# Letting each operation of a hybrid decoder layer carry its own last wait

## What was changed

`Waits` gets a second method, `on`, which puts the wait on the operation itself rather than into an instruction ahead of it; it too is left out when the value has been waited for before. In most functions of all four engines one wait, the one that usually comes last, is moved onto the operation by it; the others remain separate instructions, in front. In loops over heads or chunks only the first operation carries the wait, since the later ones find the value already met. The waits for a free PSUM bank, done by `take`, are now either on the first matmul or done by `room` and `wait_ge`. The queue of the DMA issues (SyncE) is unchanged, and so is the order of the operations on every engine.

```diff
     def wait_ge(self, sem, value):
-        if value > self.met.get(sem, 0):
+        if sem is not None and value > self.met.get(sem, 0):
             self.met[sem] = value
             self.e.wait_ge(sem, value)
+
+    def on(self, op, sem, value):
+
+        if sem is not None and value > self.met.get(sem, 0):
+            self.met[sem] = value
+            op._wait_ge(sem, value)
+        return op
...
-            def take(bank):
-                if bank in freed:
-                    w.wait_ge(*freed[bank])
+            def room(bank):
+
+                return freed.get(bank, (None, 0))
...
                     for c in range(8):
-                        mm = e.matmul(banks[bk][:, bl * 256:(bl + 1) * 256], w_in_sb[:, c, col:col + 128], hT[r % 2][:, c, :],
-                                      start=(c == 0), stop=(c == 7))
+                        mm = w.on(e.matmul(banks[bk][:, bl * 256:(bl + 1) * 256], w_in_sb[:, c, col:col + 128], hT[r % 2][:, c, :],
+                                           start=(c == 0), stop=(c == 7)), *room(bk))
...
             def ZA(r, bp):
-                w.wait_ge(t_ZA, 2 * r + bp + 1)
                 if r == 1:
                     w.wait_ge(a_cast, ACT_ALL)
                     w.wait_ge(v_cast, DVE_ALL)
                 if r >= 2:
                     w.wait_ge(v_mixA, yo(TILES[r - 2][1]) + 1)
-                e.activation(half(sza[r % 2], 256, bp), psum((G_ZA, r, bp)), AF.Silu).then_inc(a_ZA, 1)
+                w.on(e.activation(half(sza[r % 2], 256, bp), psum((G_ZA, r, bp)), AF.Silu), t_ZA, 2 * r + bp + 1).then_inc(a_ZA, 1)
...
                 y = yo(i)
-                w.wait_ge(t_out, 2 * y + hf + 1)
                 w.wait_ge(d_xres[y % 3], 16 * (y // 3 + 1))
                 o = xres[y % 3][:, 512 * hf:512 * hf + 512]
-                e.tensor_tensor(o, banks[bank_of[("out", i, hf)]][:], o, ALU.add).then_inc(v_res, 1)
+                w.on(e.tensor_tensor(o, banks[bank_of[("out", i, hf)]][:], o, ALU.add), t_out, 2 * y + hf + 1).then_inc(v_res, 1)
...
                 y = yo(i)
-                w.wait_ge(v_rsf, y + 1)
-                e.tensor_tensor(rsf[y % 2][:], rsf[y % 2][:], mhalf[:, 0:1], ALU.pow).then_inc(g_rsf, 1)
+                w.on(e.tensor_tensor(rsf[y % 2][:], rsf[y % 2][:], mhalf[:, 0:1], ALU.pow), v_rsf, y + 1).then_inc(g_rsf, 1)
```

More of the change, by code:

```diff
@@ L286, in proj_bank @@
                 bank_of[key] = bk
-                take(bk)
                 return bk
@@ L296, in prepare @@
                     bk = proj_bank(key)
+                    w.on(e.matmul(banks[bk][:], ones1[:], row, start=True, stop=False), *room(bk))
                     freed[bk] = (read, 1)
-                    e.matmul(banks[bk][:], ones1[:], row, start=True, stop=False)
                     for h in range(4):
@@ L337, in feat_sample @@
                     for c in range(8):
-                        mm = e.matmul(banks[bk][:, hs(b)], w_in_sb[:, c, col:col + 128], hTS[:, c, :], start=(c == 0), stop=(c == 7))
+                        mm = w.on(e.matmul(banks[bk][:, hs(b)], w_in_sb[:, c, col:col + 128], hTS[:, c, :], start=(c == 0), stop=(c == 7)), *room(bk))
                 mm.then_inc(full, 1)
@@ L347, in rows @@
                 for c in range(8):
-                    mm = e.matmul(banks[bk][:], src[:, c, :], w_in_sb[:, c, 512 * g:512 * g + 512], start=(c == 0), stop=(c == 7))
+                    mm = w.on(e.matmul(banks[bk][:], src[:, c, :], w_in_sb[:, c, 512 * g:512 * g + 512], start=(c == 0), stop=(c == 7)), *room(bk))
                 mm.then_inc(full, 1)
@@ L353, in scores_of @@
                 for h in range(4):
-                    e.matmul(banks[SC][0:64, hs(h)], Kv[:, h, t0:t0 + 64], Qv[:, h, t0:t0 + 128], start=True, stop=True)
+                    w.on(e.matmul(banks[SC][0:64, hs(h)], Kv[:, h, t0:t0 + 64], Qv[:, h, t0:t0 + 128], start=True, stop=True), *room(SC))
                     mm = e.matmul(banks[SC][64:128, 128 * h + 64:128 * h + 128], Kv[:, h, t0 + 64:t0 + 128],
@@ L365, in scores @@
                 r, t0 = i // 2, 128 * (i % 2)
-                take(SC)
                 w.wait_ge(g_Q, r + 1)
@@ L370, in scores @@
                 freed[SC] = (v_sTm, i + 1)
-                take(TB)
                 w.wait_ge(g_Kh, r + 1)
@@ L376, in scores_sample @@
             def scores_sample():
-                take(SC)
                 w.wait_ge(g_QS, 1)
-                w.wait_ge(g_KS, 1)
                 for h in range(4):
-                    mm = e.matmul(banks[SC][:, hs(h)], KtS[:, h, :], QtS[:, h, :], start=True, stop=True)
+                    mm = w.on(e.matmul(banks[SC][:, hs(h)], KtS[:, h, :], QtS[:, h, :], start=True, stop=True), g_KS, 1)
                 mm.then_inc(t_scS, 1)
                 freed[SC] = (v_sTmS, 1)
-                take(TB)
                 w.wait_ge(g_KhS, 1)
@@ L391, in o_u @@
                 t0 = 128 * (i % 2)
-                take(OB)
+                w.wait_ge(*room(OB))
                 w.wait_ge(v_Spb, i + 1)
-                w.wait_ge(v_sTm, i + 1)
                 w.wait_ge(v_I, xo(i) + 1)
                 for h in range(4):
-                    e.matmul(banks[OB][:, hs(h)], Qv[:, h, t0:t0 + 128], Spb[i % 2][:, hs(h)], start=True, stop=False)
+                    w.on(e.matmul(banks[OB][:, hs(h)], Qv[:, h, t0:t0 + 128], Spb[i % 2][:, hs(h)], start=True, stop=False), v_sTm, i + 1)
                     mm = e.matmul(banks[OB][:, hs(h)], sTm[i % 2][:, hs(h)], Vt[i % 4][:, hs(h)], start=False, stop=True)
@@ L400, in o_u @@
                 freed[OB] = (v_on, yo(i) + 1)
-                take(UB)
-                w.wait_ge(v_KhT, i + 1)
+                w.wait_ge(*room(UB))
                 for h in range(4):
-                    mm = e.matmul(banks[UB][:, hs(h)], KhT[i % 2][:, hs(h)], Vt[i % 4][:, hs(h)], start=True, stop=True)
+                    mm = w.on(e.matmul(banks[UB][:, hs(h)], KhT[i % 2][:, hs(h)], Vt[i % 4][:, hs(h)], start=True, stop=True), v_KhT, i + 1)
                 mm.then_inc(t_u, 1)
@@ L416, in state @@
                 for h in range(4):
-                    mm = e.matmul(banks[bk][:, 8 * h:8 * h + 8], s0b[q % 2][:, hs(h)], QtS[:, h, 8 * q:8 * q + 8], start=True, stop=True)
+                    mm = w.on(e.matmul(banks[bk][:, 8 * h:8 * h + 8], s0b[q % 2][:, hs(h)], QtS[:, h, 8 * q:8 * q + 8], start=True, stop=True), *room(bk))
                 mm.then_inc(t_q, 1)
@@ L423, in state @@
                 for h in range(4):
-                    mm = e.matmul(banks[bk][:, hs(h)], KhTm[q % 2][:, hs(h)], VtS[:, hs(h)], start=True, stop=True)
+                    mm = w.on(e.matmul(banks[bk][:, hs(h)], KhTm[q % 2][:, hs(h)], VtS[:, hs(h)], start=True, stop=True), *room(bk))
                 mm.then_inc(t_uq, 1)
@@ L446, in mix @@
                 Wb, vh_ = (WbdTb, vhatS) if i == SI else (WcTb, vhat[i % 4])
-                take(SC)
                 w.wait_ge(a_vhat, xo(i) + 1)
                 for h in range(4):
-                    mm = e.matmul(banks[SC][:, hs(h)], vh_[:, hs(h)], Wb[:, hs(h)], start=True, stop=True)
+                    mm = w.on(e.matmul(banks[SC][:, hs(h)], vh_[:, hs(h)], Wb[:, hs(h)], start=True, stop=True), *room(SC))
                 mm.then_inc(t_m, 1)
@@ L456, in onT @@
                     return
-                take(TB)
-                w.wait_ge(v_on, yo(i) + 1)
+                w.wait_ge(*room(TB))
                 for h in range(4):
-                    mm = e.transpose(onT_ps[:, hs(h)], on[yo(i) % 2][:, hs(h)], idb[:])
+                    mm = w.on(e.transpose(onT_ps[:, hs(h)], on[yo(i) % 2][:, hs(h)], idb[:]), v_on, yo(i) + 1)
                 mm.then_inc(t_onT, 1)
@@ L467, in out @@
                 bk = proj_bank(("out", i, hf))
-                w.wait_ge(v_mixA, yo(i) + 1)
-                w.wait_ge(g_mixB, yo(i) + 1)
+                w.wait_ge(*room(bk))
                 w.wait_ge(a_cast, ACT_ALL)
                 w.wait_ge(v_cast, DVE_ALL)
+                w.wait_ge(v_mixA, yo(i) + 1)
                 for c in range(8):
-                    mm = e.matmul(banks[bk][:], mixT[yo(i) % 2][:, c, :], w_out_sb[:, c, 512 * hf:512 * hf + 512], start=(c == 0), stop=(c == 7))
+                    mm = w.on(e.matmul(banks[bk][:], mixT[yo(i) % 2][:, c, :], w_out_sb[:, c, 512 * hf:512 * hf + 512], start=(c == 0), stop=(c == 7)),
+                              g_mixB, yo(i) + 1)
                 mm.then_inc(t_out, 1)
@@ L535, in cast @@
                         g = W_ORDER[gi]
-                        w.wait_ge(d_par, 16)
-                        e.activation(w_in_sb[:, c, 512 * g:512 * g + 512], wst[k % NSLOT], AF.Copy, scale=ngc[:, c:c + 1]).then_inc(a_cast, 1)
+                        w.on(e.activation(w_in_sb[:, c, 512 * g:512 * g + 512], wst[k % NSLOT], AF.Copy, scale=ngc[:, c:c + 1]), d_par, 16).then_inc(a_cast, 1)
                     else:
                         hf = gi - 7
-                        w.wait_ge(d_par, 16)
                         gain = ghn[:, c:c + 1] if c < 4 else 1.0
```

(37 more changed lines are left out.)

209 lines of the change are left out of this document (69 added, 140 removed).

## The program it belongs to

```python
h = _rms_norm(x, norm_g)
proj = jnp.einsum('bld,de->ble', h, w_in)
q, f, i, z_a, u, v, z_b = jnp.split(proj, splits, axis=-1)
qf = jax.nn.silu(q)
forget = lbr + (1.0 - lbr) * jax.nn.sigmoid(f)
logf = jnp.log(forget)
k = 1.0 - forget
o_a, s_new = _hgrn2_chunked(qf, logf, k, i, s0)   # S_t = diag(f_t) S_{t-1} + k_t v_t^T, o_t = S_t^T q_t
o_a = _rms_norm(o_a, hgrn_norm_g) * jax.nn.silu(z_a)
u = jax.nn.gelu(u)
v_n = _layer_norm(jax.nn.gelu(v), sgu_ln_g, sgu_ln_b)
sgu = u * _chunk_spatial_mix(v_n, w_s, b_s)       # causal mix of positions in chunks of 128
o_b = sgu * jax.nn.silu(z_b)
mixed = jnp.concatenate([o_a, o_b], axis=-1)
out = x + jnp.einsum('ble,ed->bld', mixed, w_out)
y = _rms_norm(out, final_norm_g)
```

## Baseline

| what | before |
|---|---|
| time, median of 3 runs | 391.6 us (389.21 to 393.89) |
| span of the profiled execution, slowest core (core 7) | 389.6 us |
| spans of the 8 cores in it | 382.6 to 389.6 us |
| TensorE (PE) busy | 331.9 us, 85% |
| VectorE (DVE) busy | 269.7 us, 69% |
| ScalarE (ACT) busy | 261.6 us, 67% |
| GpSimd (POOL) busy | 212.2 us, 54% |
| mean granted TensorE clock of core 7, as a part of full speed | 0.962 |
| chain of waits: PE, ACT, DVE, issue, POOL, DMA | 46%, 13%, 12%, 11%, 8%, 7% |

### Its profile

The page is one execution under the profiler, slowest core; times in us unless marked ns, Lnnn a source line. Parts: engine busy times, 40 slices in busy tenths (PEclk is TensorE's granted clock), DMA queues, the critical chain, the costliest instruction groups (busy, mean ns, idle before and its releaser), DMA issues.

```text
span 389.6 us, 8982 instructions; the slowest of 8 cores (382.6 to 389.6 us)
## 1 busy us (share of the span) xinstructions
PE 331.9 (85%) x2808; PEld 235.4 (60%) x2808; DVE 269.7 (69%) x591; ACT 261.6 (67%) x519; POOL 212.2 (54%) x188
## 2 busy tenths in 40 slices
PE   0286398989899899999999999999899999979980
PEld 0165287634676687578657865677648765735840
DVE  0327597769654999679967996667378648775853
ACT  3339969856554697579766976587648983783832
POOL 2512480044272548644865485718982777566773
PEclk9999599989699999999999999999999999989997
DMA  7988999997342536351625153400640043300243
GB/s 198 294 267 217 315 269 259 298 246 218 111 135 83 172 101 215 84 190 56 217 84 190 54 191 108 164 2 3 216 162 3 18 146 108 110 2 1 87 163 129
DMA packets 36913, 57.31 MB, mean 147 GB/s; under 512 B 2818, under 2 KB 20098, under 8 KB 36868
## 3 DMA queue, kind: packets, MB, share of 16 engines
q1 hardware_dynamic: 36868, 56.76, 46.6%
HBM read 42.85 MB, written 13.89 MB: 146 GB/s over the span
## 4 chain that ended last, share of the span: by engine, by line
PE 46%; ACT 13%; DVE 12%; issue 11%; POOL 8%; DMA 7%; SPq 1%; POOLq 0%; DVEq 0%; ACTq 0%
PE bank L326 19%; PE bank L473 11%; PE bank L348 8%; DMA gu<-w_out 3%; DMA idf<-c_idf 3%; ACT Tt L570 2%; DVE Spb L910 2%; ACT L570 2%; DVE t1all L972 2%; PE bank L311 2%; POOL xres L1153 1%; ACT L597 1%; DMA xin<-xp 1%; SPq L1198 1%; ACT on L677 1%
## 5 line engine op out<-in xcount | busy, mean ns | idle before, releaser
L326 PE MATMUL bank<-hT,w_in_sb 128*128 128x256 bf16 x1280 | 152.7, 278 | 8.1 <-DVE w_in_sb L783 6.1
L326 PEld LDWEIGHTS bank<-hT,w_in_sb 128*128 128x128 bf16 x1280 | 125.5, 100 | 27.0 <-issue 9.6
L473 PE MATMUL bank<-w_out_sb,mixT 128*128 128x512 bf16 x272 | 63.0, 385 | 4.4 <-POOL mixT L1182 3.0
L348 PE MATMUL bank<-w_in_sb,hT 128*128 128x512 bf16 x256 | 59.7, 382 | 0.4 <-DVE hT L798 0.3
L473 PEld LDWEIGHTS bank<-w_out_sb,mixT 128*128 128x128 bf16 x272 | 26.5, 99 | 35.3 <-issue 6.4
L1153 POOL TENSOR_TENSOR xres<-xres,gf_bc 128x1024 f32<-128x1024 f32 (+1 forms) x17 | 38.1, 2242 | 13.0 <-ACT xres L725 13.0
L348 PEld LDWEIGHTS bank<-w_in_sb,hT 128*128 128x128 bf16 x256 | 24.3, 99 | 27.9 <-issue 3.5
L1182 POOL TENSOR_TENSOR mixT<-t1all,gu 128x512 bf16<-128x512 bf16 x16 | 20.5, 1281 | 29.9 <-DVE t1all L972 29.6
L996 DVE TENSOR_TENSOR xres<-bank,xres 128x512 f32<-128x512 f32 x34 | 23.1, 685 | 15.7 <-PE bank L473 15.3
L1137 POOL TENSOR_TENSOR rso<-rso,mhalf 128x4 f32<-128x4 f32 x17 | 17.6, 1036 | 28.9 <-DVE rso L947 28.9
L661 ACT ACTIVATE vhat<-gv,vrs 128x512 bf16<-128x512 f32 x16 | 12.4, 807 | 29.7 <-DVE vrs L863 29.7
(11 more groups left out here) (180 smaller groups left out, 716.3 us busy)
## 6 DMA issues: line engine op xcount, KB each, us to landing
xin<-xp SPq DMA_DIRECT2D x16, 512.0 KB, 5.7
xres<-xp SPq DMA_DIRECT2D x16, 512.0 KB, 4.8
yp<-xres SPq DMA_DIRECT2D x14, 512.0 KB, 3.3
xres<-w_in SPq DMA_DIRECT2D x20, 256.0 KB, 7.2
s0buf<-s SPq DMA_DIRECT2D x16, 256.0 KB, 2.9
ss_o<-s0buf SPq DMA_DIRECT2D x16, 256.0 KB, 2.6
mixT<-w_in SPq DMA_DIRECT2D x8, 256.0 KB, 6.6
s0buf<-w_in SPq DMA_DIRECT2D x5, 256.0 KB, 8.3
```

Source lines behind the costliest of these rows:

```text
L326: mm = e.matmul(banks[bk][:, bl * 256:(bl + 1) * 256], w_in_sb[:, c, col:col + 128], hT[r % 2][:, c, :], start=(c == 0), stop=(c == 7))
L348: mm = e.matmul(banks[bk][:], src[:, c, :], w_in_sb[:, c, 512 * g:512 * g + 512], start=(c == 0), stop=(c == 7))
L473: mm = e.matmul(banks[bk][:], mixT[yo(i) % 2][:, c, :], w_out_sb[:, c, 512 * hf:512 * hf + 512], start=(c == 0), stop=(c == 7))
```

## On the chip

Faster: a run takes 2.9% less time than it did.

| what | before | after |
|---|---|---|
| time, median | 392.75 us (389.21 to 395.52) | 380.74 us (378.55 to 384.48) |
| ratio to before, 95% interval | | 0.9708 (0.9665 to 0.9751) |
| span of the profiled execution, slowest core | 389.6 us | 376.3 us (core 4) |
| instructions in that profile | 8982 | 8049 |

The kernel is 2.9% faster, 12.0 us between the medians. In some executions the cores of one die or of both ran slower at a lower granted clock; the medians count these executions, the ratios leave them out. The 933 instructions that are gone are wait instructions; the operations are the same ones.

What follows compares the result with a forecast made beforehand. It took TensorE to bound the middle and short handovers between engines the end. Handovers of 5.1 us, 3.9 us with the middle counted by two thirds, plus 0.6 us for table loads gave 4.5 us: 387.1 us, range 382.0 to 391.6 us.

Steps and rivals of the forecast that it cites:

- About 0.06 us of these 0.09 us go at a handover: Engine-to-engine handovers on the chain of waits: with the wait on the operation, about 0.06 of 0.09 us disappears at each.
- Two thirds of the 30 wait instructions of the tail go, 0.06 us each, 1.2 us: After 353 us: 20 wait instructions removed from the chain of waits, at 0.06 us each, save 1.2 us.
- Waits in front of the operation stay: At nearly every handover one separate wait instruction goes; waits in front of it stay, and no work is added.
- 3.4 us, of which two thirds: Before the tail: 0.5 us per 40 us, 3.4 us over 270 us, counted by two thirds as TensorE is little idle.
- The loading of the weights, "0.5 us": While the weights are loaded: perhaps 0.5 us saved by shorter handovers.
- 0.6 us from table loads: ScalarE: a 1.28 us table load moving ahead of the carried wait hides part of that wait; 0.6 us in all.
- The other side, weight loads held back (395.1 us): TensorE: carried waits stop weight loads running under the previous matmul, costing 8.0 us; chance of over 1% slower 0.07.

## Review

### Why the prediction's gain was too low

It forecast 387.1 us and a gain of 4.5 us; the kernel took 380.7 us, 12.0 us less than before and outside the range of 382.0 to 391.6 us. The direction was right, and so was the price of one handover. The sum missed because it gave nothing for the new order of the waits and counted every delay at its own length.

**The main cause.** The change does two things. It puts the wait that comes last behind the others, and it puts it on the operation. Either gives about half. With the new order alone and nothing carried the kernel took 384.65 us beside 390.69 us (ratio 0.9877, 0.9815 to 0.9939). The largest piece of it that was found is one function of GpSimd, the product that completes the input of the output projection: with only its wait for VectorE's `t1all` moved behind its two other waits the old kernel took 386.44 us beside 390.69 us (0.9924, 0.9877 to 0.9972), and with only this function put back, the changed kernel took 387.42 us and kept 0.8% of its 2.9% (0.9919 against 0.9708). Three wait instructions in front of the product, the late one first, made it start 0.26 us after its release, 0.02 us after VectorE's last scan; it then took 3.20 us and TensorE waited 2.98 us for it. Started 0.10 to 0.17 us before the scan it takes 1.15 us, and the scan 3.13 to 3.20 us instead of 2.28 us, which TensorE does not wait for there. The stage from the last scan to the last residual addition went from 41.3 to 38.1 us by that one line.

A part of these 3.2 us is TensorE's clock. Behind the wait of 2.98 us its granted clock was 0.50 (1.2 GHz) on 5 of the 8 cores, and the stage took 41.1 to 42.6 us there, against 39.7 us on the three at 1.00. With the function put back in the changed kernel 7 of 8 cores had it; in the nine profiled kernels in which the product comes first no core had it in this stage, which took 36.6 to 38.9 us.

**The second cause** is the carried waits of VectorE and GpSimd. With these two engines alone carrying, in the new order, the ratio was 0.9749 (0.9728 to 0.9770), 1.3% below the order alone. This holds with the late product gone: with the product late and everything else as in the changed kernel, the gain over the kernel before was only 0.8%. From the release to the start VectorE behind GpSimd needs 24 ns where it needed 93 ns, GpSimd behind VectorE 68 ns where it needed 133 ns.

**"About 0.06 us of these 0.09 us go at a handover": right.** It was 0.07 us on VectorE behind TensorE in the chain of waits.

**"Two thirds of the 30 wait instructions of the tail go, 0.06 us each, 1.2 us": the step that failed.** The stage from the last scan to the last residual addition lost 4.4 us (41.3 to 36.9 us), 3.2 us of them by the order of one function's waits. The prediction added up the chain as if every piece kept its length. A shift of 0.12 us turned round which of two engines came first, and 3.2 us hung on that. The profile of the kernel before had it in view: a product of 3.21 us in the chain of waits, behind three wait instructions in a row, where the mean of its line on the page of the profile was 1281 ns:

```profile
L1182 POOL TENSOR_TENSOR mixT<-t1all,gu 128x512 bf16<-128x512 bf16 x16 | 20.5, 1281 | 29.9 <-DVE t1all L972 29.6
```

**"Waits in front of the operation stay": true, but their place changed, and that was worth half of the gain.** A wait instruction that is already met delays the operation by its 0.06 us only if it stands behind the one that ends last; in front of it, it has been gone through by then. From `t1all` to the product it was 0.27 us with the late wait first of three, 0.14 us with it last, and 0.08 us with it carried. The prediction gave all the gain to the instruction that vanishes and none to the order.

**The middle, "3.4 us, of which two thirds": right in size, in part by luck.** Seven rounds went from 223.5 to 220.8 us, 2.7 us against 2.3 us. But the forecast counted shorter handovers alone, and the parts measured are others: with the order alone the rounds took 222.0 us, with VectorE and GpSimd carrying on top 219.4 us, and with only the activations behind a table load carrying 225.2 us (one profile each, median of the cores).

**The loading of the weights, "0.5 us": too low in the profiles, but not settled.** The first residual addition began 114.8 us after the start in the kernel before and 109.5 us in the kernel after, 5.3 us earlier. But cores of one execution differ there by 4 to 5 us, and with the one line moved in the old kernel, which changes nothing before that function's first product at 107 us, this product was already 1.5 us earlier. So part of it is the difference between two executions, in a stage in which the DMA engines are 90% busy.

**"0.6 us from table loads": mechanism right, no gain found.** The load does start under the carried wait; ScalarE's idle time before its 41 loads fell from 18.75 to 4.13 us. With their 41 waits separate again the time was 379.29 us (0.9714), the same as with all of them carried (0.9708). Most of what is hidden is slack: at the start the first tile is ready 1.7 us earlier (9.3 against 11.0 us), and the weights are then waited for. With only these activations carrying, the first scan began 1.5 us before that of the order alone (31.5 against 33.0 us), and the seven rounds took 3.2 us more (225.2 against 222.0 us); why was not tried.

**The other side, weight loads held back (395.1 us): did not happen.** The mean weight load stayed at 100 ns, which by itself would not show a load that begins late; but with TensorE alone carrying, in the new order, the ratio was 0.9873, the same as with the order alone (0.9877), and not 2% above it.

**What stays open.** Putting the one function back cost the changed kernel 8.2 us by ratio, 6.7 us by the medians, and the intervals leave 1.4 to 2.8%; the stage behind the last scan explains 4.9 us. The kernel's time is that of its slowest core; the median of the eight cores' spans was 381.3 us with the function put back and 375.4 us with it as changed (mean over the executions that the ratios count), 5.9 us, so about 1 us is left beside that stage. In the profiles 1.5 us of difference lie ahead of the first residual addition (111.0 against 109.5 us), where executions differ by themselves. Why TensorE's clock fell on 5 of 8 cores behind the same wait and not on the other three is not shown. That the scan and the product hold each other up is shown by turning their order both ways; that shared ports are the reason is the account of the Trainium skill's page "SBUF — State Buffer", section "SBUF: two separate sides", with which the lengths agree to about 0.2 us. The 0.4% between the kernel with VectorE and GpSimd carrying and the one with all four lies within the intervals.

### What to carry to other kernels

Where an operation needs several waits as separate instructions, put the one that ends last in the last place; it adds no instruction and was worth 1.2% here. Then carry that wait on the operation, first on the engines that hand short operations to each other. In a profile look for instances of an operation that take two or three times their line's mean: each may be a collision that a tenth of a microsecond turns round, and a sum of small savings will not show it. If TensorE waits for such an instance, look at its granted clock behind the wait as well.

### What the runs showed of the hardware

A GpSimd product that starts 0.02 us after a VectorE scan with two inputs in SBUF ends 0.94 us after it (340.27 + 3.20 against 340.25 + 2.28), although it takes 1.15 us where it starts first; a scan that starts 0.17 us after the product takes 3.13 us, not 2.28 us. So small a difference in start decides this on all 8 cores alike, in every one of the eleven kernels profiled.

Behind a wait of 3.0 us, in which TensorE was all but idle, its granted clock was 0.50 on 12 of 16 cores of the two kernels with the late product, and 1.00 on all 72 cores of the nine others, where it waited 0.6 to 0.9 us.

A wait instruction behind the one that ends last costs its own passage: 265 ns from the release to the product with two behind, 143 ns with none behind it, 79 ns with the wait on the operation.

A table load of ScalarE is not held by the wait of the activation behind it, and the activation begins 0.01 us after the load's end if it is released by then.
